# An identity matmul repeated on TensorE ahead of the last batch of expert rows

**Profile.** One profiled execution on the slowest core, in us unless ns is written; L12 is line 12 of the kernel. 1 busy time (PEld: TensorE's weight loads), 2 busy tenths in 40 slices (PEclk: granted clock), 3 DMA queues, 4 the chain that ended last, 5 costly groups with the idle time before them and its releaser, 6 DMA issues.

```text
span 378.8 us, 2734 instructions; the slowest of 8 cores (372.2 to 378.8 us)
## 1 busy us (share of the span) xinstructions
PE 235.3 (62%) x904; PEld 89.0 (23%) x904; DVE 222.8 (59%) x491; ACT 66.2 (17%) x128; POOL 84.7 (22%) x93
## 2 busy tenths in 40 slices
PE   1849599999999766986063542554255435553254
PEld 1424144433337424533011110111011101110011
DVE  0779758830486752299996766467564453544361
ACT  2690361242302221002100021000110000000011
POOL 3026500000000000048224313331233123315000
PEclk9858688888888685788559668676667686766879
DMA  7999969979999999999999999999999999999991
GB/s 189 356 344 337 339 228 309 331 247 300 338 334 344 342 339 340 340 343 313 320 345 341 343 337 339 345 343 328 313 341 345 336 344 335 345 351 337 302 328 51
DMA packets 17873, 121.08 MB, mean 320 GB/s; under 512 B 2114, under 2 KB 2370, under 8 KB 3908
## 3 DMA queue, kind: packets, MB, share of 16 engines
q0 software_dynamic: 9792, 67.11, 52.5%
q1 hardware_dynamic: 7776, 53.61, 42.2%
q10 hardware_dynamic: 292, 0.19, 0.2%
HBM read 120.64 MB, written 0.26 MB: 319 GB/s over the span
## 4 chain that ended last, share of the span: by engine, by line
DMA 35%; PE 33%; DVE 13%; POOL 5%; ACT 2%; issue 2%; POOLq 0%; DVEq 0%
DMA ring<-uv,row_idx 28%; DMA ring<-uv,half_idx 7%; PE psum L1088 6%; PE psum L917 5%; PE psum L923 5%; PE psum L861 5%; PE psum L851 5%; DVE ring L567 3%; POOL hT L358 3%; DVE ring L781 3%; POOL ring L377 2%; PE psum L1038 2%; PE psum L963 1%; PE psum L1002 1%; POOL ring L388 1%
## 5 line engine op out<-in xcount | busy, mean ns | idle before, releaser
L1088 PE MATMUL psum<-ring,conv_u 128*64 128x512 f32 x256 | 87.7, 843 | 107.7 <-DVE conv_u L793 106.7
L781 DVE CUSTOM_DVE_ANT_0 ring<-ring,psum 128x1024 f32<-128x1024 f32 x64 | 77.6, 1221 | 70.7 <-DMA ring<-uv,row_idx 67.3
L377 POOL DMA_INDIRECT ring<-uv,row_idx x60 | 60.0, 1000 | 228.2 <-DVE row_idx L760 121.8
L1088 PEld LDWEIGHTS psum<-ring,conv_u 128*64 128x64 f32 x256 | 23.4, 194 | 171.4 <-DVE conv_u L793 119.4
L567 DVE CUSTOM_DVE_ANT_0 ring<-ring,silu_c 128x1024 f32<-128x1024 f32 x44 | 53.6, 1268 | 1.3 <-DMA ring<-stream 1.3
L547 ACT ACTIVATE gelu<-dots 128x4 f32<-128x4 f32 x16 | 3.3, 205 | 165.8 <-DVE dots L781 165.8
L917 PE MATMUL psum<-hT,probs 128*128 128x512 f16 x64 | 20.2, 474 | 9.5 <-ACT probs L449 5.1
L1038 PE MATMUL psum<-ring,own 128*64 128x256 f32 (+1 forms) x96 | 19.0, 564 | 0.7 <-ACT own L520 0.7
L358 POOL TENSOR_TENSOR hT<-hT,rstd 128x512 f32<-128x512 f32 x8 | 13.8, 1755 | 24.0 <-PE psum L897 15.9
L923 PE MATMUL psum<-rows,hT 128*128 128x512 f16 x64 | 17.8, 428 | 0.0
L851 PE MATMUL psum<-ring,h_own 128*66 128x512 f32 x32 | 17.4, 702 | 0.0
(11 more groups left out here) (153 smaller groups left out, 262.1 us busy)
## 6 DMA issues: line engine op xcount, KB each, us to landing
ring<-stream SPq DMA_DIRECT2D x48, 1024.0 KB, 20.6
hT<-xT SPq DMA_DIRECT2D x4, 512.0 KB, 8.8
keys_sb<-keys SPq DMA_DIRECT2D x1, 1024.0 KB, 21.8
ring<-uv,row_idx POOLq DMA_INDIRECT x60, 25.1
ring<-uv,half_idx POOLq DMA_INDIRECT x8, 25.6
out<-tmp SPq DMA_DIRECT2D x1, 128.0 KB, 1.7
out<-tmp ACTq DMA_DIRECT2D x1, 128.0 KB, 1.8
par_sb<-par ACTq DMA_DIRECT2D x1, 48.5 KB, 7.2
```

Source lines behind the costliest of these rows:

```text
L377: pool.indirect_dma_start(out=block(n), out_offset=None, in_=uv, in_offset=bass.IndirectOffsetOnAxis(ap=row_idx[:, g, k:k + 1], axis=0)).t ...
L781: dve.tensor_tensor_reduce(out=w, in0=w, in1=bank(TWIN_BANK, 2), scale=1.0, scalar=0.0, op0=ALU.mult, op1=ALU.add, accum_out=dots[:, n // ...
L1088: ins = pe.matmul(bank(V_BANK)[OWN * a:OWN * a + OWN, :], w_diag[:, n // BATCH % 2, n % BATCH, :], w[:, BANK * a:BANK * a + BANK], start=( ...
```

**Starting point.**

- time, median of 3 runs: 379.04 us (378.73 to 379.40)
- profiled execution, its own time: 380.57 us
- its span, slowest core (core 6): 378.8 us
- spans of the cores 0 to 7: 376.1, 375.9, 375.1, 377.0, 372.2, 376.3, 378.8, 377.5 us
- TensorE matmul busy, core 6: 235.3 us (62%)
- VectorE busy, core 6: 222.8 us (59%)
- the v matmuls (L1088) busy / idle ahead of them: 87.7 / 107.7 us
- indirect gathers (L377, L383, L388): 68, median 25 us from issue to landing
- DMA over the span: 121.08 MB, mean 320 GB/s

**Reference program.**

```python
def peer_ffn(h, w_pq, sub_keys, u, v):
    ...                                   # product-key scores, top 16 per head: eidx, g
    def chunk(args):
        xc, ec, gcw = args
        a = jnp.einsum("td,thkd->thk", xc, u[ec])
        w = (gcw * jax.nn.gelu(a.astype(jnp.float32))).astype(xc.dtype)
        return jnp.einsum("thk,thkd->td", w, v[ec])
    ...

x = x + g2 * rms_norm(y, ffn_post_gain[l])
```

**Modification.** A helper `keep_busy` multiplies the 128 x 128 float32 identity by itself into PSUM bank 7, which nothing reads any more. Ahead of block 60, and so behind the matmuls of block 59 in TensorE's program, it is called four times with six matmuls each; the calls wait for the dot products of 60, 61, 62 and 63 blocks to be done.

```diff
@@ in the program of TensorE
+            def keep_busy(times, spare=7):
+
+                for _ in range(times):
+                    pe.matmul(bank(spare)[:, 0:P], ident[:, :], ident[:, :], start=True, stop=True)
+
             def add_halves(r, sum_bank):
...
             for n in range(BLOCKS):
+                if n == SPLIT:
+
+                    for done in range(SPLIT, BLOCKS):
+                        pe.wait_ge(s_dot, done)
+                        keep_busy(6)
                 if n % BATCH == 0:
                     pe.wait_ge(s_wd, n // BATCH + 1)
                 w = v_rows(pe, n)
```

**Estimate beforehand.** The last batch sets the end, its v rows landing one by one. Fillers delay it by 4.6 us on core 7 and 2.0 on core 6; a rise of 2.6 us was taken, for 381.6 us, between 380.0 and 383.2.

**After the run.** New time over old: 1.0063, so slower.

The kernel takes 381.98 us (median of 22 runs, 380.68 to 383.22) against 379.49 us for the kernel before (median of 22 runs, 377.07 to 382.21). The ratio is 1.0063, with a 95% interval of 1.0044 to 1.0082: a rise of about 2.4 us. The interval leaves out 1, so the rise is clear of the noise, though small. The profiled execution took 382.35 us; the spans of its cores are 377.9, 377.6, 378.7, 380.5, 378.5, 380.0, 379.7 and 380.1 us. Core 3 is the slowest.

What follows compares the result with a forecast made beforehand.

Steps and rivals of the forecast that it cites:

- The price of one filler: Identity matmuls behind batch 14: estimated at 0.27 us for one, about 6.4 us for all 24.
- The last batch back to back: Batch 15 with all v rows landed: four blocks at about 0.86 us each, 3.5 us.
- the two cores that were worked out: End of batch 15: core 7 at 377.2 instead of 372.6 us (+4.6), core 6 at 375.9 instead of 373.9 (+2.0).
- That the four waits don't matter: Waits between the filler groups hardly hold them up: core 7's dot product done at 365.44, batch 14 ended at 367.33 us.
- That the place is the cost, not the work,: Fillers stand in order behind batch 14, running on core 7 to about 373.7 us; last weights were ready at 368.68 us.
- That there is no slow clock to repair: Last batch: granted clock already 1.00 on core 7, so a busier TensorE wins nothing on the slow cores.
- The rival case: In the gap: fillers of only 0.2 us hold the clock up, saving about 1 us, for 378.2 us; faster had chance 0.04.

**Why the prediction was right.**

The forecast was 381.6 us, a rise of 2.6 us from the fillers standing in TensorE's order ahead of the last batch. Measured was 381.98 us, a ratio of 1.0063 or 2.4 us. The main cause is that order: the 24 identity matmuls (the fillers) stand between the matmuls of batch 14 and those of batch 15, the last, and take 5.56 us, but TensorE had only about 2.4 us free there, so the last batch starts 3.8 us (median of the cores) after its weights are ready instead of 0.06 us. Part of the delay is given back, because the v rows, which the last batch used to wait for, have all landed by then: it takes 3.65 us in place of 4.61 us.

- **The sum.** Read with medians of the eight cores: the idle time between batch 14 and batch 15 was 2.39 us, and it is gone; the fillers add 5.49 us there (their 5.56 us less the 0.07 us by which their first record overlaps batch 14); the last batch gives back 0.96 us. 5.49 - 2.39 - 0.96 = 2.1 us, beside a measured rise of 2.4 us. The profiled pair shows 2.8 us from the weights of batch 14 to the end of batch 15 (12.42 to 15.25 us), because batch 14 happened to take 0.55 us longer in the profile after.
- **The price of one filler** was estimated at 0.27 us, from matmuls of two half-width pairs with their latency at the end. It measured 5.56 / 24 = 0.232 us. **The last batch back to back** was put at 3.5 us and took 3.65 us. The two misses are 0.9 us too much and 0.15 us too little. With the measured sizes the two cores that were worked out rise by 3.9 us in place of 4.6, and by 1.3 us in place of 2.0. The forecast of 2.6 us was picked between the two cores and not worked out from them, so that it came within 0.2 us of the measured rise is in part luck. The Trainium skill (TensorE: Matmul & The Clock Gate, section LDWEIGHTS) gives a weight load as the number of its columns over 1.2, in ns: for the 128 columns here, an estimate of 107 ns. The stretch of 48 records in 5.56 us is one weight load and one matmul record every 116 ns, close to that figure. But the matmul alone would give it too: the v matmuls of 512 columns ran in steps of 0.43 us at the granted clock of 1.00, and a quarter of that is 0.11 us. No run here varies the columns of the fillers to separate load from matmul.
- **That the four waits don't matter** held. The prediction named the dot product of block 61 as done at 365.44 us; by the order of the rows it is that of block 62, the one that the last of the four waits asks for, so its argument was stronger than it said. With the waits kept and the matmuls taken out, the last batch started 0.26 us after its weights on every core, and the ratio to the kernel before was 1.0020 (0.9978 to 1.0062), too wide to decide by itself.
- **That the place is the cost, not the work,** was shown in two ways. The same 24 matmuls one batch earlier, in an idle gap in which they fit, gave a ratio of 1.0007 (0.9975 to 1.0040; medians 381.35 and 380.56 us), and delayed no batch 14 in the profile. Twice the number in the place of the change gave 1.0189 (1.0146 to 1.0231), with 5.3 us more in the tail (from the weights of batch 14 to the end of batch 15) for 5.36 us more of matmuls.
- **That there is no slow clock to repair** held nearly. The prediction read a clock of 1.00 in the last batch of one core and inferred it for the slow cores. In the profiled execution before, seven of the eight cores ran the last batch at 1.00. The exception was core 5, whose span of 376.3 us was not the longest. Its windows before the change (PE, PEld, DVE, ACT, POOL, granted clock, DMA share, GB/s) show the half clock at the start of the batch:

```profile
364.00:366.00 2.00, 0.00 (x0) 0.00 (x0) 1.56 (x4) 0.59 (x2) 0.00 (x0) 0.94 0.42 172
366.00:368.00 2.00, 1.69 (x4) 0.53 (x6) 0.26 (x1) 0.90 (x1) 0.00 (x0) 0.50 0.10 39
368.00:370.00 2.00, 2.00 (x10) 0.69 (x8) 0.00 (x0) 0.00 (x0) 0.00 (x0) 0.70 0.03 10
```

  There the last batch took 5.07 us in place of about 4.6 us. The rival case, that fillers which hold the clock up win about 1 us, had about 0.5 us on one core to win. Its own price didn't carry it either: 24 fillers of 0.2 us are 4.8 us, more than the idle stretch ahead of the last batch on any core (0.75 to 3.19 us). That the slowest core of unprofiled runs often has the half clock there, as that case assumed, no run shows, since they record only a core's mean clock; with the waits kept and the matmuls taken out, the last batch of the profiled execution ran at 1.00 on all eight cores. With the fillers ahead of it the last batch ran in 3.65 us on every core after the change, core 5 included. The Trainium skill (TensorE: Matmul & The Clock Gate, section What's actually happening) says that TensorE is throttled when idle and that activity releases the throttle; by that rule, the trace agrees, with 0.50 behind the idle stretch above and 1.00 throughout the fillers and the last batch on core 3 after the change. But a clock that is held up gains nothing where the fillers end only after the work behind them was ready.
- **What the prediction didn't see** is that the change puts batch 14 on the path: its sums take the end of batch 14 as given. Before, batch 14 ended 2.39 us (median) ahead of batch 15 and its duration was free; after, every delay of it is passed on. With fillers ahead of both batches, batch 14 took 3.71 us instead of 6.12 us, and the stretch from its weights to the end of batch 15 fell from 15.25 to 12.85 us. The time agrees in direction only: the ratio to the kernel before was 1.0028 (0.9986 to 1.0069), an interval that still holds the 1.0063 of the change.

What stays open: whether 12 fillers cost anything. Their ratio was 0.9998 (0.9958 to 1.0037), while the tail on the profiled cores was 0.5 us longer. By the medians it is the longer batch 14 that shows (6.23 us in place of 5.57 us), which runs ahead of the fillers: the stretch between the two batches grew by 0.4 us to 2.81 us, and the last batch was 0.8 us shorter. Why batch 14, with no fillers ahead of it, takes anything from 5.1 to 6.7 us, no run separates. And the profiles are one execution each, so a difference of half a microsecond between their medians is no more than a hint.

**What to carry to other kernels.**

Filler work on an in-order engine is free only if it ends before the real work behind it is ready. Measure the gap from the end of the work before to the release of the work behind (2.4 us here) and keep the fillers well under it on the core where that gap is shortest (0.75 us here, in one profiled execution); a wait on an earlier stage's semaphore doesn't bound their end, since it may be over before the first of them starts. And before warming an engine, look at the granted clock of the very stretch that is to gain: here it was already full on seven of eight cores, and that stretch waited for data.

**What the runs showed of the hardware.**

A clock held up in one batch can be missing in the next. With the 24 fillers ahead of batch 14 in place of ahead of batch 15, batch 14 took 3.65 us on seven of the eight cores, with a granted clock of 1.00, and ended about 2 us sooner. So the idle stretch ahead of the last batch grew, from 2.39 to 3.37 us at the median, and on core 0 the clock fell from 1.00 to 0.50 during 3.0 us of idling; at the median of the cores the last batch then took 5.37 us in place of 4.61 us. Before the change, batch 14 itself began at 0.50 and reached 1.00 only on its way, and on seven of the eight cores the level then lasted through the shorter gap into the last batch. The total didn't show it clearly (ratio 1.0007, 0.9975 to 1.0040), as the tail grew by only 0.5 us (12.42 to 12.92 us) against a spread of some microseconds between runs.

The length of an idle stretch alone didn't tell whether the clock fell. Before the change, core 5 idled 2.88 us ahead of the last batch and the clock was 0.50 when it began; core 6 idled 3.19 us and it stayed at 1.00. With the fillers ahead of batch 14, 2.2 us of idling behind 5.6 us of unbroken fillers was enough on core 6: the granted clock was 1.00 until 360 us and 0.53 from there to 362 us.
